# Reordering the projection stage of a token-mixer block, and starting the recurrence on a narrower wait

**Profiler page.** How to read it: one execution, slowest core, us unless ns; L and a number is a source line. 1 busy time by engine, 2 the same in 40 slices (tenths; PEclk the granted TensorE clock), 3 DMA queues, 4 the chain that set the end, 5 groups by cost and what they waited for, 6 DMA issues and landing times.

```text
span 3586.7 us, 57595 instructions
## 1 busy us (share of the span) xinstructions
PE 3408.6 (95%) x25629; PEld 2120.0 (59%) x25629; DVE 1923.2 (54%) x3158; ACT 903.4 (25%) x1836; POOL 50.5 (1%) x117
## 2 busy tenths in 40 slices
PE   7998879998999999789999999999999999999998
PEld 2445655547888898444444444445566546777753
DVE  2036764526676666645555650125988675444524
ACT  3005650014454545221000000100011312233310
POOL 2000000000000000100000000000000000000000
PEclk9999999998999999899999999999999999999999
DMA  6001003300000000321211102113011121010021
GB/s 239 0 0 71 1 24 110 115 1 8 18 4 18 4 4 4 115 97 62 71 65 47 44 21 97 62 50 105 24 36 36 60 71 59 24 36 24 1 88 65
DMA packets 110715, 177.24 MB, mean 49 GB/s; under 512 B 5443, under 2 KB 66626, under 8 KB 109826
## 3 DMA queue, kind: packets, MB, share of 16 engines
q1 hardware_dynamic: 101234, 141.59, 11.8%
q10 hardware_dynamic: 9232, 31.97, 2.5%
HBM read 147.33 MB, written 26.21 MB: 48 GB/s over the span
## 4 chain that ended last, share of the span: by engine, by line
PE 84%; DVE 10%; ACT 4%; DMA 1%; issue 1%; ACTq 0%; DVEq 0%; SPq 0%
PE psum_all L66 83%; DVE sbuf_all L91 3%; ACT sbuf_all L72 3%; DVE sbuf_all L99 2%; DVE sbuf_all L81 2%; PE psum_all L111 1%; ACT L72 1%; DMA sbuf_all<-in_w_mod 1%; DVE sbuf_all L105 1%; DVE sbuf_all L88 0%; DMA sbuf_all<-in_w_up 0%; DVE sbuf_all L111 0%; DMA yd_spill<-sbuf_all 0%; DVE sbuf_all L75 0%; DVE sbuf_all L87 0%
## 5 line engine op out<-in xcount | busy, mean ns | idle before, releaser
L66 PE MATMUL psum_all<-sbuf_all 64*64 64x64 f32 (+10 forms) x24858 | 3310.3, 318 | 138.0 <-ACT sbuf_all L72 45.5
L66 PEld LDWEIGHTS psum_all<-sbuf_all 64*64 64x64 f32 (+3 forms) x24858 | 2035.5, 157 | 1388.5 <-issue 993.4
L72 ACT ACTIVATE sbuf_all<-psum_all 128x256 f32<-128x256 f32 (+3 forms) x886 | 362.6, 426 | 1486.3 <-PE psum_all L66 1356.4
L91 DVE SCALAR_TENSOR_TENSOR sbuf_all<-sbuf_all 128x520 f32<-128x520 f32 (+9 forms) x791 | 583.8, 771 | 22.2 <-PE psum_all L66 4.9
L81 DVE TENSOR_TENSOR sbuf_all<-sbuf_all 128x640 f32<-128x640 f32 (+11 forms) x537 | 449.3, 861 | 145.2 <-ACT sbuf_all L72 103.0
L72 ACT ACTIVATE sbuf_all<-sbuf_all 128x64 f32<-128x64 f32 (+13 forms) x464 | 263.4, 580 | 823.6 <-DVE sbuf_all L75 355.2
L75 DVE COPY sbuf_all<-psum_all 128x256 f32<-128x256 f32 (+6 forms) x137 | 71.0, 526 | 482.0 <-PE psum_all L66 457.3
L72 ACT ACTIVATE sbuf_all<-psum_all,sbuf_all 128x1280 f32<-128x1280 f32 (+5 forms) x212 | 164.2, 780 | 325.7 <-PE psum_all L66 286.9
L81 DVE TENSOR_TENSOR sbuf_all<-sbuf_all,psum_all 128x512 f32<-128x512 f32 (+2 forms) x160 | 101.8, 639 | 251.9 <-PE psum_all L66 250.7
L105 DVE COPY_PREDICATED sbuf_all<-sbuf_all,psum_all 128x256 f32<-128x256 int32 (+2 forms) x296 | 144.0, 490 | 71.8 <-PE psum_all L66 66.1
L87 DVE TENSOR_SCALAR sbuf_all<-sbuf_all 128x128 f32<-128x128 f32 (+10 forms) x150 | 58.2, 425 | 166.1 <-ACT sbuf_all L72 162.9
(11 more groups left out here) (21 smaller groups left out, 166.2 us busy)
## 6 DMA issues: line engine op xcount, KB each, us to landing
sbuf_all<-in_w_mod SPq DMA_DIRECT2D x12, 2048.0 KB, 8.4
sbuf_all<-in_w_up SPq DMA_DIRECT2D x22, 1024.0 KB, 7.7
sbuf_all<-in_w_in SPq DMA_DIRECT2D x6, 2048.0 KB, 8.8
x_spill<-sbuf_all SPq DMA_DIRECT2D x16, 512.0 KB, 2.7
sbuf_all<-in_conv_w_in SPq DMA_DIRECT2D x16, 512.0 KB, 5.2
sbuf_all<-in_gla_w_in SPq DMA_DIRECT2D x8, 1024.0 KB, 5.3
sbuf_all<-in_w_down SPq DMA_DIRECT2D x4, 1792.0 KB, 7.5
hid_spill<-sbuf_all ACTq DMA_DIRECT2D x9, 512.0 KB, 2.6
```

Of the source, the lines that this page charges most:

```text
L66: return self.e.matmul(out, lhsT, rhs, start=start, stop=stop, skip_group_check=True)
L72: return self.e.activation(out, in_, func, bias=bias, scale=scale, **kw)
L91: return self.e.scalar_tensor_tensor(out, a, s, b, op0, op1) if self.e is not None else Unissued()
```

**Starting point.**

- median of 3 runs: 3575.64 us (3570.86 to 3584.54)
- profiled execution: 3588.43 us, span 3586.7 us
- mean granted TensorE clock: 0.973
- TensorE (PE) busy: 3408.6 us, 95%
- VectorE (DVE) busy: 1923.2 us, 54%
- ScalarE (ACT) busy: 903.4 us, 25%
- chain that ended last: PE 84%, DVE 10%, ACT 4%, DMA 1%, issue 1%
- projection stage in that chain: one stretch of PE products from 537.92 us, 260.57 us long

**Reference program.**

```
mod = silu(cond) @ w_mod + b_mod
parts, parts_c = h @ w_in, h_c @ w_in            # 1024 tokens, 256 context tokens
rw, rw_c = dwconv(parts[..., :1696], conv), dwconv(parts_c[..., :1696], conv)
r, k, v, wl, al, gl = split(rw, (512, 1024, 1536, 1568, 1600))
kk = heads(k * k_k); kk = kk / max(norm(kk), 1e-12)
w_lat = tanh(wl)
for direction in (forward, backward):
    w = -softplus(-(w0 + w_lat @ w2)) - 0.5;  decay = exp(-exp(w))
    a = sigmoid(a0 + al @ a2);                k_dir = k * (1 + (a - 1) * k_a)
    y += scan(r, decay, k_dir, v, kk, a)      # 8 heads of 64, context first, then tokens
g = sigmoid(gl) @ g2
```

**Modification.** The projections run in another order: low-rank, values, receptance, keys; the weight loads follow, the low-rank block taking one of the two weight slots first. Values are turned in the steps n = 1 to 4, in which the sums of the adaptive-norm blocks also stand (they stand in n = 1 to 8, as before). Tanh and sigmoid of the low-rank features are taken in step 1. The small matrices `w2`, `a2`, `g2` and the spill of receptance and keys are issued from SyncE inside the stage. The recurrence's TensorE program waits for the second of the two activations, and its first four banks for what ended their last use; its ScalarE program waits for the stage's last product; VectorE and GpSimd wait as before, without the spill.

```diff
--- before.py
+++ after.py
@@ -887,7 +887,7 @@
 
 LANE = 2560
 HALVES = (slice(0, HEAD), slice(HEAD, P))
-PROJECTED = [(part, j) for part in range(3) for j in range(4)]
+PROJECTED = [(part, j) for part in (2, 0, 1) for j in range(4)]
 LOWRANK = (("lconv", 0, 2 * LORA), ("gconv", 2 * LORA, GATE))
 
 
@@ -906,7 +906,7 @@
     K.reset = sb.view(K.before_at, 256)
     K.half_ident, K.minus_ident = sb.view(K.later_at, 64), sb.view(K.later_at + 64, 64)
     K.mod_acc = sb.view(at - 512, 512)
-    K.rw_blocks = K.slots(K.weights.views[0:2])
+    K.rw_blocks = K.slots([K.weights.views[1], K.weights.views[0]])
     K.mod_blocks = K.slots(K.weights.views[2:3])
     K.rk_dram = K.nc.dram_tensor("rk_spill", (P, 2, 2, ALL), F32).ap()
 
@@ -934,6 +934,13 @@
             done = te.matmul(bank[:, j:j + 1], K.mod_acc[:, j * P:(j + 1) * P], K.ones[:, 0:1])
         done.then_inc(*J.t.tick("mod_sum", block))
 
+    w = open_project_block(K, te, ("lowrank",), 2 * LORA + GATE)
+    for name, c0, m in LOWRANK:
+        for s, (a, b) in enumerate(RSPANS):
+            bank = open_bank(K, te, name, s)
+            product(te, bank[0:m, 0:b - a], lambda k: w[:, k, c0:c0 + m], lambda k: hT[:, k, a:b],
+                    KD).then_inc(*J.t.tick(name, s))
+    K.rw_blocks.end(("lowrank",), J.t.now())
     for n, (part, j) in enumerate(PROJECTED):
         if j == 0:
             w = open_project_block(K, te, ("rw", part), RW)
@@ -945,17 +952,8 @@
             K.rw_blocks.end(("rw", part), J.t.now())
         if 1 <= n <= 8:
             mod_sum(3 + n)
-        if part == 2 and j:
-            turn_values(j - 1)
-    w = open_project_block(K, te, ("lowrank",), 2 * LORA + GATE)
-    for name, c0, m in LOWRANK:
-        for s, (a, b) in enumerate(RSPANS):
-            bank = open_bank(K, te, name, s)
-            product(te, bank[0:m, 0:b - a], lambda k: w[:, k, c0:c0 + m], lambda k: hT[:, k, a:b],
-                    KD).then_inc(*J.t.tick(name, s))
-        if name == "lconv":
-            turn_values(3)
-    K.rw_blocks.end(("lowrank",), J.t.now())
+        if 1 <= n <= 4:
+            turn_values(n - 1)
 
 
 def raw_columns(s):
@@ -987,23 +985,17 @@
             K.bank.end(("values", j, c0), J.s.now())
 
     se.wait_ge(*J.g.by("pads"))
-    for part, j in PROJECTED:
-        raw_rows(P, "rw", part, j)
-        if part == 2 and j:
-            turn_values(j - 1)
-        if (part, j) == (1, 3):
-            se.wait_ge(*J.v.by("conv", 1, 3))
-            se.dma_start(K.rk_dram, K.rkv[:, 2:4]).then_inc(*K.dma("spill_rk").tick())
     for name, _, m in LOWRANK:
         raw_rows(m, name)
-        if name == "lconv":
-            turn_values(3)
-    se.wait_ge(*J.v.by("lowrank", "gconv"))
-    wa = K.wa[0:LORA, :]
-    se.activation(wa, wa, ACT.Tanh).then_inc(*J.s.tick())
-    se.wait_ge(*J.s.now())
-    gl = K.gl[0:GATE, :]
-    se.activation(gl, gl, ACT.Sigmoid).then_inc(*J.s.tick())
+    for n, (part, j) in enumerate(PROJECTED):
+        raw_rows(P, "rw", part, j)
+        if n == 1:
+            se.wait_ge(*J.v.by("lowrank", "gconv"))
+            wa, gl = K.wa[0:LORA, :], K.gl[0:GATE, :]
+            se.activation(wa, wa, ACT.Tanh).then_inc(*J.s.tick())
+            se.activation(gl, gl, ACT.Sigmoid).then_inc(*J.s.tick("tanh"))
+        if 1 <= n <= 4:
+            turn_values(n - 1)
 
 
 def project_vector(K, ve):
@@ -1042,11 +1034,16 @@
         ve.tt(K.mod[:, cols], K.bank.view("mod_sum", block)[:, 0:4], K.col["b_mod"][:, cols], ALU.add).then_inc(*J.v.tick())
         K.bank.end(("mod_sum", block), J.v.now())
 
+    for name, _, m in LOWRANK:
+        taps = [K.col[f"{name}{t}"][0:m, 0:1] for t in range(3)]
+        ve.wait_ge(*J.s.by("raw", name))
+        conv(K.wa if name == "lconv" else K.gl, K.raws.view(name), taps, m, name == "lconv", "lowrank", name)
+        K.raws.end((name,), J.v.now())
     for n, (part, j) in enumerate(PROJECTED):
         taps = [K.col[f"rconv{t}"][:, part * 4 + j:part * 4 + j + 1] for t in range(3)]
         ve.wait_ge(*J.s.by("raw", "rw", part, j))
-        if part == 2:
-            ve.wait_ge(*K.dma("spill_rk").final())
+        if part != 2 and j >= 2:
+            ve.wait_ge(*J.t.by("values", 3, 16))
         dst = K.vfeats[:, j, :] if part == 2 else K.rkv[:, j, part, :]
         conv(dst, K.raws.view("rw", part, j), taps, P, True, "conv", part, j)
         K.raws.end(("rw", part, j), J.v.now())
@@ -1054,11 +1051,6 @@
             mod_sum(2 + n)
         if n < 8:
             mod_products(4 + n)
-    for name, _, m in LOWRANK:
-        taps = [K.col[f"{name}{t}"][0:m, 0:1] for t in range(3)]
-        ve.wait_ge(*J.s.by("raw", name))
-        conv(K.wa if name == "lconv" else K.gl, K.raws.view(name), taps, m, name == "lconv", "lowrank", name)
-        K.raws.end((name,), J.v.now())
 
 
 def project_pool(K, ge):
@@ -1115,14 +1107,23 @@
         src = w_mod[:, block * 512:(block + 1) * 512].rearrange("(k p) n -> p k n", p=P)
         sy.dma_start(block_view(slot, 512), src).then_inc(*K.dma("mod_block").tick(block))
 
+    inputs(("lowrank",), 3 * RW, 2 * LORA + GATE)
+    inputs(("rw", 2), 2 * RW, RW)
+    modulation(4)
     inputs(("rw", 0), 0, RW)
+    for block in range(5, 8):
+        modulation(block)
     inputs(("rw", 1), RW, RW)
-    for block in range(4, 8):
-        modulation(block)
-    inputs(("rw", 2), 2 * RW, RW)
     for block in range(8, 12):
         modulation(block)
-    inputs(("lowrank",), 3 * RW, 2 * LORA + GATE)
+    sy.wait_ge(*K.project.t.by("rw", 0, 3, 2))
+    lora = K.dma("lora")
+    for d, n in enumerate(("fwd", "bwd")):
+        sy.dma_start(K.lora[0:LORA, d, :], K.io[f"w2_{n}"][0]).then_inc(*lora.tick())
+        sy.dma_start(K.lora[LORA:2 * LORA, d, :], K.io[f"a2_{n}"][0]).then_inc(*lora.tick())
+    sy.dma_start(K.g2[0:GATE, :], K.io["g2"][0]).then_inc(*lora.tick())
+    sy.wait_ge(*K.project.v.by("conv", 1, 3))
+    sy.dma_start(K.rk_dram, K.rkv[:, 2:4]).then_inc(*K.dma("spill_rk").tick())
 
 
 
@@ -1349,6 +1350,7 @@
     K.lanes.append(lane_memory(lambda: split[0], lambda: split[1], lambda: sb.take(512)))
     K.first_inverse = [K.level["lower"][:, 2 * d:2 * d + 2, :].rearrange("p m (u x) -> p (m u) x", u=2) for d in range(2)]
     K.scan_bank = K.slots([K.ps[:, i * BANK:(i + 1) * BANK] for i in range(4)])
+    K.scan_bank.ended = K.bank.ended
     K.used_bank, K.state_bank = K.ps[:, 4 * BANK:4 * BANK + C], K.ps[:, 5 * BANK:5 * BANK + C]
     K.out_bank = K.slots([K.ps[:, i * BANK:i * BANK + 4 * C] for i in (6, 7)])
     K.order = scan_orders()
@@ -1381,7 +1383,7 @@
 
 
 def scan_start(K, eng):
-    for s in (*K.project.ends(), K.dma("spill_rk").final()):
+    for s in K.project.ends():
         eng.wait_ge(*s)
 
 
@@ -1389,7 +1391,9 @@
     N = K.scan
     T, V, S = N.t, N.v, N.s
     lw, cc, t1, aa = K.work
-    scan_start(K, te)
+    te.wait_ge(*K.project.s.by("tanh"))
+    for n in range(4):
+        K.scan_bank.held[n] = K.bank.held[n]
 
     def open_scan(*key):
         return open_bank(K, te, *key, ring=K.scan_bank)
@@ -1602,6 +1606,8 @@
             s, h = at
             n = slice(10 * h, 10 * h + 10)
             cmid = K.gains[s % 2][:, n]
+            if s == 1:
+                ve.wait_ge(*K.dma("spill_rk").final())
             ve.wait_ge(*V.by("middle", s))
             ve.tt(c3[:, n], c3[:, n], cmid.unsqueeze(2).broadcast_to([P, 10, C]), ALU.subtract).then_inc(*V.tick("centre", s, h))
         elif kind == "past":
@@ -1734,12 +1740,7 @@
     N = K.scan
     T, V, S = N.t, N.v, N.s
     lw, cc, t1, aa = K.work
-    scan_start(K, se)
-    lora = K.dma("lora")
-    for d, n in enumerate(("fwd", "bwd")):
-        se.dma_start(K.lora[0:LORA, d, :], K.io[f"w2_{n}"][0]).then_inc(*lora.tick())
-        se.dma_start(K.lora[LORA:2 * LORA, d, :], K.io[f"a2_{n}"][0]).then_inc(*lora.tick())
-    se.dma_start(K.g2[0:GATE, :], K.io["g2"][0]).then_inc(*lora.tick())
+    se.wait_ge(*K.project.t.final())
     c3 = cc.rearrange("p (n t) -> p n t", t=C)
     for kind, *at in K.order["s"]:
         if kind == "key_squares":
```

**Estimate beforehand.** The prediction took TensorE to bound the projection stage. It summed 3576 us + 18 (bank waits) - 9.4 (seam) - 2 (clock) to about 3583 us, range 3568 to 3596 us.

**After the run.** Change in run time: +0.59%.

The changed kernel took 3600.22 us (median of 7, 3594.16 to 3605.96) against 3579.83 us (7 runs, 3570.86 to 3586.07) for the kernel before: ratio 1.0059, 95% interval 1.0044 to 1.0074, so it is slower by about 20 us.

What follows compares the result with a forecast made beforehand.

Steps and rivals of the forecast that it cites:

- Four waits of about 4.5 us, 18 us in all: Projection stage, steps 2, 3, 4 and 6: TensorE stands about 4.5 us for a bank, four times, 18 us lost.
- The seam gives back 9.4 us and not 12, because the keys are now last: Seam: squares of the keys 8.3 us after the last product instead of 17.7 us, a gain of about 9.4 us.
- The new stops may cost about 2 us of clock, as much as the seam gives back: Projection stage: the new stops may cost as much clock as the 2 us or so the seam may give back.
- A shorter pause at the seam gives back about 2 us of clock: Start of the recurrence, granted clock 0.69 after long idle time: a shorter one may give back 2 us or so.
- Sum: Whole kernel: 3576 + 18 - 9.4 - 2 = about 3583 us, 0.2% slower, within the half per cent.

**Why the prediction failed on the size: the clock behind the waits.**

The main cause of the slowdown is the ring of eight PSUM banks, which are handed out in the order in which they are opened. The change puts three banks for turned values into steps of the projection stage that also take three for products and one for a sum, seven of eight banks per step, and the next bank in order is then one that VectorE frees only behind the taps of the present block. TensorE, which bounds this stage, stood there four times for 4.84 us, and its clock was down to half behind each wait. With VectorE's 0.16 us read-out of the sum moved ahead of the taps and nothing else touched, the kernel took 3569.6 us instead of 3600.2 us, and the stage 260.4 us instead of 288.8 us. The time of the kernel before was 3579.8 us. Below, the seam is the time from the stage's last product to the recurrence's first 64x64 products.

- **Four waits of about 4.5 us, 18 us in all: right.** The prediction counted which bank each step meets. The trace of the changed kernel has four waits of 4.84 us, 19.4 us, each released by VectorE's 128x4 read of the sum, in steps 2, 3, 4 and 6 as it said.
- **The seam gives back 9.4 us and not 12, because the keys are now last: right.** It gave 10.3 us (47.7 to 37.5 us). The prediction had the squares of the keys, which the recurrence needs, 8.3 us after the last product, where they came 17.7 us after it before the change; they came 8.3 us after it. TensorE's narrower wait at the start of the recurrence is worth 3.2 us of the gain: with the wide wait put back on the kernel with the read-out moved, the key norms were read out 16.5 us after the last product instead of 13.3 us.
- **The new stops may cost about 2 us of clock, as much as the seam gives back: wrong, and this is the step that failed.** It stood in the text and not in the sum, which took 2 us off for the seam alone. The stage grew by 28.2 us, 19.4 us of waits and 8.8 us of slower products: between the first two waits the granted clock was 0.88, a mean of 0.50 (1.2 GHz) in the 4.7 us behind the wait and 1.00 (2.4 GHz) in the last 16.8 us. When TensorE made products that nobody reads (five of 0.85 us) in each wait, so that it stood for 0.51 us and not 4.84 us, the clock between the waits was 1.00 and the stage 8.6 us shorter. A step took 25.05 us there, 20.8 us without those five products; in the changed kernel the three steps took 23.2, 22.9 and 22.7 us, about 2 us more for each wait. Such products where TensorE never waits gave nothing back (21 of them made the stage 306.5 us, 17.8 us more). A wait of 4.84 us thus costs about 7 us here.
- **A shorter pause at the seam gives back about 2 us of clock: too much.** No row gave this size. The granted clock of the whole seam was 0.67 before and 0.77 after, but 0.69 with the read-out moved. A gain in clock had to show between the squares of the keys and the first 64x64 products: that stretch took 30.1 us before, 29.2 us after and 29.7 us with the read-out moved, so at most 0.9 us came back.
- **Sum.** The terms as measured are 19.4 + 8.8 - 10.3 = 17.9 us; the medians differ by 20.4 us, the interval of the ratio allows 16 to 26 us. The forecast was +6.6 us from a base of 3576 us (3583 us). Of the 13.8 us between that and 20.4 us, 8.8 us are the clock behind the waits, 1.4 us the longer waits, 1.1 us the seam with its clock, and 2.5 us are not assigned, within the interval. The kernel before took 3579.8 us beside the changed one and not 3576 us, another 4 us of the miss. Without the clock term the changed kernel would have taken about 3591 us, inside the stated range of 3568 to 3596 us.

The Trainium skill, on the page "TensorE: Matmul & The Clock Gate", section "A second HAM failure mode: psum-queue depth-cycling", states that short idle spells of TensorE between groups of matmuls, when it cycles through PSUM banks, let its clock swing between the two levels, and that throughput pays for each return. This case's traces agree: 0.88 with waits of 4.84 us for a bank, 1.00 with 0.51 us.

**What to carry to other kernels.**

When different kinds of work share one ring of buffers in program order, count the openings per step and ask which consumer holds the buffer that comes round next; a rare, tiny read-out that stands behind a long operation on its engine can stop the engine that bounds the stage. Put such read-outs ahead of the long work. When a bounding TensorE gets new stops, price each as the wait plus the slower products behind it (here 4.84 us and about 2 us), not as the wait alone.

**What the runs showed of the hardware that was not expected.**

The recurrence, measured from its first 64x64 products to a late group of eight transposes and with the same 15957 matmuls in every kernel, took 757.8 us in the changed kernel (granted clock 0.95, TensorE busy 706.7 us) and 738.4 us when products that nobody reads filled the four waits (0.97, 689.6 us). The three kernels with such products in the projection stage, wherever they stood and with or without waits, took 738.4, 742.2 and 741.5 us. The four without them took 757.8 us (changed), 756.6 us (before), 751.6 us (read-out moved) and 758.6 us (read-out moved and wide wait). These are single executions, but the medians of the three kernels say the same: each is 9 to 14 us below what its stage alone would give. So twenty added products of 0.85 us each did not show in full: in the kernel with the read-out moved, which has no waits, they lengthened the stage by 16.9 us and the kernel by 8 us. The recurrence pauses often, and how much of it ran at the lower clock differed between kernels whose instructions there are the same (a mean of 0.95 to 0.97). What in the earlier stage decides this was not settled; the kernel before spread over 3569.0 to 3588.1 us in 23 runs, the one with filled waits over 3575.4 to 3579.5 us in 12.

The Trainium skill, on the page "TensorE: Matmul & The Clock Gate", section "Part 1: The HAM clock gate (the "warmup" mystery)", says that the number of matmuls that run slow varies from run to run with the phase that the monitor of TensorE's activity has at the kernel's start. The spread of the kernel before fits that; the narrow spread of the kernel with filled waits suggests that a kernel's own timing has a say too. No run here shows that phase.
